# Alternating the blocks without and with output on each core of a gated delta-rule transformer layer

### What is the reference?

```python
h = adaln(x, g_norm_mix, shift_m, scale_m)          # modulation = silu(c) @ w_ada + b_ada
p = h @ w_in                                        # 1024 -> 3592
gate_b, gate_c, h_conv, q, k, v, z, a, bt = split(p)
ya = gate_b * causal_depthwise_conv(gate_c * h_conv, conv_w_mix)       # 3 taps
ya = rms_norm per group of 64, times g_conv_out
q, k, v = split(silu(causal_depthwise_conv([q, k, v], conv_w_qkv)))    # 4 taps
q, k = l2_normalize(q), l2_normalize(k)             # 4 heads of 128
o = chunked_gated_delta_rule(q, k, v, g_dec, beta)  # state [4, 128, 128], carried from token to token
y = concat([ya, rms_norm(o, g_dn_out) * silu(z)]) @ w_out
x = x + gate_m * y
h = adaln(x, g_norm_ffn, shift_f, scale_f)
x = x + gate_f * ((silu(h @ w_gate) * (h @ w_up)) @ w_down)            # hidden 2816
out = adaln(x, g_norm_final, shift_o, scale_o)
```

### What does the change do?

The blocks of a sequence go to its two cores in turn. A core runs pre block, block with output, pre block, and so on (`full(b)` is `b % 2 == 1`), 8 pairs in all. Every second block of x is now `x_pre`, and the mask is applied after block 0.

- In a pair (b, f = b+1), with p = b-1: the projections of b are beside the transposes of p's output; the output projection of p beside the convolutions of b; the projections of f beside the scalars of b; z of f and the first 8 of 22 hidden tiles of p's feed-forward part, with their part of the down projection, beside the delta rule of b; the rest of the feed-forward part beside the delta rule of f, as are the norms of the next two blocks.
- The down projection is split: its first third is added to X by itself.
- q, h and c of a pre block are not projected. Their last tokens, which f's convolutions need, come from the last 8 columns of the pre block's normed input (`h1tail`), by 3 x 32 matmuls of 8 columns in f.
- k and v weights are loaded through the ring for every block from 2 on, the pre blocks too.
- The 16 modulation steps, 72 casts (48 before, some halved) and 60 folds (30 before, of half the size) are placed in pairs 0 and 1. Modulation weights land in pieces of 1 MB.
- Ring loads are placed by a pass over the steps (`place_loads`), each behind the last use of the slot's old contents.

```diff
-    x_v = [x_pre.rearrange("(n t p) d -> n p t d", t=NT, p=P)[i] for i in range(nblk_pre)]
-    x_v += [x_own.rearrange("(n t p) d -> n p t d", t=NT, p=P)[i] for i in range(nblk_own)]
+    x_v = [(x_own if b % 2 else x_pre).rearrange("(n t p) d -> n p t d", t=NT, p=P)[b // 2] for b in range(NB)]
...
         def full(b):
-            return b >= nblk_pre
+            return b % 2 == 1
...
+        def place_loads(steps):
+
+            first, last = {}, {}
+            for i, step in enumerate(steps):
+                for key in keys_of(*step):
+                    first.setdefault(key, i)
+                    last[key] = i
...
+                else:
+                    at = last[plan[n - NSLOT]]
+                if key[:2] in (("o", 1), ("d", 1)):
+                    at = max(at, steps.index(("fold", NFOUT if key[0] == "o" else NFOLD)))
...
+        def ffn_first(b):
+            out = [(s, b, J) for J in range(8) for s in ("ffn_g", "ffn_u")]
+            return out + [("ffn_down", b, hf, 0, tt) for hf in range(2) for tt in range(NT)]
...
+            casts = [("cast", i) for i in range(72)]
+            folds = [("fold", i) for i in range(NFOLD + 1)]
+            late = []
+            for b in range(0, NB, 2):
+                f, p, last = b + 1, b - 1, b + 2 == NB
+                begun = b == 0
+                if begun:
+                    yield from ada_later(weave(proj_kv(b), norm_steps(f, 0), casts[:8], ada_steps([4])))
+                    yield from ada_later(weave(conv_steps(b), norm_T_steps(f, 0), casts[8:16], ada_steps([5])))
+                    yield from ada_later(weave(proj_kv(f), scal_steps(b), ada_steps([6, 7]), casts[16:24]))
+                    yield from ada_later(weave(z_steps(f), chunk_steps(b, 3), ada_steps([8, 9, 10, 11]), folds[:8], casts[24:28]))
+                    yield from ada_later(weave(conv_steps(f), ada_steps([12]), folds[8:12]))
+                    yield from ada_later(weave(hc_steps(f) + branch_steps(f), scal_steps(f), casts[28:34], folds[12:17]))
+                    more, casts = [("gap",)] * 4 + ada_steps([13, 14, 15]) + [("gap",)] * 8, casts[34:]
+                    extra = [casts[:14], [("gap",)] * 28 + folds[17:24]]
+                else:
+                    op = [("out_proj", p, tt) for tt in range(NT)]
+                    yield from [("x_load", p, 1, tt) for tt in range(NT)]
+                    yield from weave(proj_kv(b), [("o_T", p, c) for c in range(NT)] + late)
+                    yield from weave(op, conv_steps(b), norm_T_steps(f, 0))
+                    first = b == 2
+                    yield from weave(proj_kv(f), scal_steps(b), norm_steps(p, 1), *([casts[14:24], folds[24:30]] if first else []))
+                    part = z_steps(f) + ([] if first else ffn_first(p))
+                    yield from norm_T_steps(p, 1)
+                    yield from weave(part, chunk_steps(b, 3), *([casts[24:], folds[30:42]] if first else []))
+                    yield from weave(conv_steps(f), *([folds[42:46]] if first else []))
+                    yield from weave(hc_steps(f) + branch_steps(f), scal_steps(f), *([folds[46:54]] if first else []))
+                    more = (ffn_first(p) if first else []) + ffn_rest(p)
+                    extra = [folds[54:] + [("gap",)] * 60] if first else []
+                    late = [("final_x", p, 3)]
+                nxt = [] if last else norm_steps(b + 2, 0) + [("gap",)] + norm_T_steps(b + 2, 0) + [("gap",)] * 2 + norm_steps(b + 3, 0)
+                yield from norm_later(ada_later(weave(more, chunk_steps(f, 3), [("gap",)] * 2 + nxt + [("gap",)] * 2, *extra)))
...
+            def tails(t, wt):
+                for j in range(4):
+                    for kc in range(8):
+                        pe.matmul(t[:, j * 8:j * 8 + 8], lhsT=wt[:, kc, j * P:(j + 1) * P], rhs=h1tail[:, kc, :], start=(kc == 0),
+                                  stop=(kc == 7))
```

More of the change, by code:

```diff
@@ L194, in emit @@
         xr = arena[:, u0 + 5184:u0 + 7232].rearrange("p (a b) -> p a b", a=2)
[L195 to L200, removed]
+        kT, ktok, v, M = (carve(1024, BF) for _ in range(4))
         qT, W, T, Q, attn = (carve(1024, BF) for _ in range(5))
@@ L208, in emit, with acts, silus, ada_stage @@
         osq = Erow
[L209 to L214, removed]
+        e0 = aoff[0]
+        aoff[0] += 3072
+        act0 = arena[:, e0:e0 + 2048].bitcast(BF).rearrange("p (a b) -> p a b", a=8)
+        act1 = arena[:, u0:u0 + 3584].bitcast(BF).rearrange("p (a b) -> p a b", a=14)
+        act0_first = arena[:, u0 + 3584:u0 + 5632].bitcast(BF).rearrange("p (a b) -> p a b", a=8)
+        sl = arena[:, e0 + 2048:e0 + 3072].rearrange("p (a b) -> p a b", a=2)
+        sl_first = arena[:, u0 + 5632:u0 + 6656].rearrange("p (a b) -> p a b", a=2)
+        gate = arena[:, e0:e0 + 1024]
+        fold_src = [arena[:, e0 + 1024 + 512 * i:e0 + 1536 + 512 * i] for i in range(2)]
+        fold_dst = [arena[:, e0 + 2048 + 256 * i:e0 + 2304 + 256 * i].bitcast(BF) for i in range(2)]
+        tmp = arena[:, e0 + 2560:e0 + 3072].rearrange("p (a b) -> p a b", a=4)
+        assert aoff[0] <= 32320, aoff[0]
+        def acts(b, J):
+            return act1[:, J - 8, :] if J > 7 else (act0_first if b == 1 else act0)[:, J, :]
+        def silus(b, i):
+            return (sl_first if b == 1 else sl)[:, i % 2, :]
+        def ada_stage(u):
+            i = u % 4 if u < 8 else u % 2
+            t = X.rearrange("p a b -> p (a b)")[:, 2048 * i:2048 * i + 2048] if i < 2 else ring_all[:, i, :].bitcast(F32)
+            return t.rearrange("p (a b) -> p a b", a=4), stage_in[i]
         def xtile(f, tt):
@@ L298, in wdn_src, with weight @@
             return wdn_bf[r0:r0 + n * P, hf * 512:(hf + 1) * 512].rearrange("(k p) c -> p k c", p=P), n, 512
+        G_B, G_C, G_H, G_Q, G_K, G_V, G_Z = range(7)
+        def weight(key):
+            kind, b = key[:2]
+            if kind == "pj":
+                t = key[2]
+                return win_src((G_Q, G_K, G_V)[t]), cast_k if t else cast_a, lambda: pj_mm.at(b, t, 3)
+            if kind == "z":
+                return win_src(G_Z), cast_z, lambda: z_mm.at(b, 3)
+            if kind == "h":
+                return win_src(G_H), cast_a, lambda: h_mm.at(b, 3)
+            if kind == "c":
+                return win_src(G_C), cast_a, lambda: c_mm.at(b, 3)
+            if kind == "b":
+                return win_src(G_B), cast_a, lambda: gb_mm.at(b, 3)
+            if kind == "o":
+                src = wout_bf[:, key[2] * 512:(key[2] + 1) * 512].rearrange("(k p) c -> p k c", p=P), 8, 512
+                return src, NFOUT - 1, lambda: op_mm.at(b, 3, key[2])
+            if kind == "d":
+                return wdn_src(key[2], key[3]), NFOLD - 1, lambda: fd_mm.at(b, key[2], key[3], 3)
+            J = min(NHC, key[2] * 4 + 4) - 1
+            return wgu_src(key[2], kind == "u"), cast_g[key[2] // 2], lambda: (fu_mm if kind == "u" else fg_mm).at(b, J)
@@ new lines, in keys_of @@
+        def keys_of(step, b=None, *at):
+            if step == "proj":
+                return [("pj", b, at[0])] if b > 1 or at == (0, 0) or (b == 1 and at[0] == 0) else []
+            if step in ("z_gate", "proj_h", "proj_c", "gate_b"):
+                return [({"z_gate": "z", "proj_h": "h", "proj_c": "c", "gate_b": "b"}[step], b)]
+            if step == "out_proj":
+                return [("o", b, 0), ("o", b, 1)]
+            if step in ("ffn_g", "ffn_u"):
+                return [(step[4], b, at[0] // 4)]
+            return [("d", b, at[0], at[1])] if step == "ffn_down" else []
@@ L318, in plan_out @@
[L318 to L337, removed]
@@ L338, in emit @@
-        plan_out(NB - 1)
-        plan_ffn(NB - 1)
+        def place_loads(steps):
[4 more added lines that the diff above has]
+                    last[key] = i
+            plan.extend(first)
+            slot_of.update((key, n) for n, key in enumerate(plan))
+            after = {}
+            for n, key in enumerate(plan):
+                if n < NSLOT:
+                    at = steps.index((("conv_v", 0, 3), ("conv_v", 0, 3), ("proj", 1, 1, 3), ("proj", 1, 2, 3))[n])
+                else:
+                    at = last[plan[n - NSLOT]]
+                if key[:2] in (("o", 1), ("d", 1)):
+                    at = max(at, steps.index(("fold", NFOUT if key[0] == "o" else NFOLD)))
+                assert at < first[key], (n, key)
+                after.setdefault(at, []).append(("wload", n))
+            return [x for i, step in enumerate(steps) for x in [step] + after.get(i, [])]
@@ L359, in chunk_steps @@
             seq += [("st_p", b), ("st_v", b), ("st_s", b)] + ([("st_o", b)] if full(b) else [])
-            out = [("gap",)] * 5 + [("lane", b, i) for i in range(5)] + [("lane_out", b), ("lane_T", b)]
-            out += [("gap",)] * (8 if full(b) else 6)
-            lanes, out = out, []
+            out = [("gap",)] * 5 + [("lane", b, i) for i in range(5)] + [("lane_out", b), ("lane_T", b)] + [("gap",)] * 8
```

(139 more changed lines are left out.)

530 lines of the change are left out of this document (206 added, 324 removed).

### What does the profiler show before the change?

One profiled execution on the slowest core, in us unless ns is written; L12 is line 12 of the kernel. 1 busy time (PEld: TensorE's weight loads), 2 busy tenths in 40 slices (PEclk: granted clock), 3 DMA queues, 4 the chain that ended last, 5 costly groups with the idle time before them and its releaser, 6 DMA issues.

```text
span 2798.1 us, 49246 instructions; the slowest of 8 cores (2644.6 to 2798.1 us)
## 1 busy us (share of the span) xinstructions
PE 2509.3 (90%) x16040; PEld 1323.2 (47%) x16040; DVE 1322.5 (47%) x2785; ACT 984.7 (35%) x1661; POOL 282.8 (10%) x572
## 2 busy tenths in 40 slices
PE   4877888777968999999999999999999999999898
PEld 2444544445535544544545454454445444544343
DVE  1146666656665445356345535524442454245412
ACT  1444443455434522522532352252225222521310
POOL 3111000110011101010110110101010101100100
PEclk9889988888979999999999999998878887888787
DMA  8766666665433254443644535453443434233433
GB/s 195 169 137 156 172 153 150 137 143 162 119 86 106 71 175 136 152 144 118 192 118 149 175 100 154 133 176 103 130 154 101 124 119 151 95 113 102 147 106 113
DMA packets 382162, 380.30 MB, mean 136 GB/s; under 512 B 110128, under 2 KB 335664, under 8 KB 381920
## 3 DMA queue, kind: packets, MB, share of 16 engines
q1 hardware_dynamic: 371680, 355.77, 42.1%
q0 software_dynamic: 10240, 21.38, 5.8%
HBM read 364.42 MB, written 52.95 MB: 149 GB/s over the span
## 4 chain that ended last, share of the span: by engine, by line
PE 73%; DVE 8%; DMA 8%; issue 6%; ACT 2%; SPq 1%; POOL 1%; DVEq 0%; ACTq 0%; POOLq 0%
PE ps L586 33%; PE ps L861 11%; PE ps L832 4%; PE ps L592 4%; PE ps L565 3%; PE ps L627 3%; PE ps L575 2%; PE ps L638 2%; DMA ring<-w_ada 2%; DMA arena<-w_down 1%; PE ps L718 1%; DMA ring<-wout_bf 1%; PE ps L736 1%; DMA arena<-b_bc 1%; PE ps L799 1%
## 5 line engine op out<-in xcount | busy, mean ns | idle before, releaser
L586 PE MATMUL ps<-arena,ring 128*128 128x512 bf16 x2816 | 697.5, 408 | 6.6 <-DMA ring<-wgu_bf 5.1
L586 PE MATMUL ps<-h1T,ring 128*128 128x512 bf16 (+1 forms) x1888 | 443.7, 388 | 22.2 <-DVE h1T L1256 9.3
L586 PEld LDWEIGHTS ps<-arena,ring 128*128 128x128 bf16 x2816 | 284.6, 103 | 352.6 <-issue 205.7
L861 PE MATMUL ps<-ring,arena 128*128 128x512 bf16 x1408 | 371.1, 417 | 0.0
L586 PEld LDWEIGHTS ps<-h1T,ring 128*128 128x128 bf16 x1888 | 183.1, 102 | 224.4 <-issue 82.3
L1800 ACT ACTIVATE arena<-ps 128x512 f32<-128x512 f32 x176 | 104.7, 597 | 489.4 <-PE ps L586 489.3
L1578 DVE TENSOR_TENSOR arena<-ps,arena 128x512 bf16<-128x512 f32 x176 | 121.5, 690 | 297.2 <-PE ps L586 282.4
L861 PEld LDWEIGHTS ps<-ring,arena 128*128 128x128 bf16 x1408 | 142.6, 105 | 164.4 <-issue 103.7
L1464 DVE TENSOR_TENSOR arena<-ps,cmb 128x512 bf16<-128x512 f32 x192 | 131.5, 686 | 112.9 <-PE ps L718 111.4
L1034 POOL TENSOR_TENSOR st<-st,prm 128x1 f32<-128x1 f32 (+2 forms) x192 | 164.5, 857 | 28.7 <-POOL st L1088 0.8
L1268 DVE CAST arena<-ps 128x512 bf16<-128x512 f32 (+1 forms) x82 | 55.6, 679 | 162.9 <-PE ps L586 162.7
(11 more groups left out here) (202 smaller groups left out, 3435.3 us busy)
## 6 DMA issues: line engine op xcount, KB each, us to landing
ring<-wgu_bf SPq DMA_DIRECT2D x80, 1024.0 KB, 7.1
ring<-win_bf SPq DMA_DIRECT2D x59, 1024.0 KB, 7.1
ring<-wdn_bf SPq DMA_DIRECT2D x32, 1024.0 KB, 6.0
xin<-x_own SPq DMA_DIRECT2D x48, 512.0 KB, 8.0
ring<-w_ada SPq DMA_DIRECT2D x10, 2048.0 KB, 13.3
xin<-x_pre SPq DMA_DIRECT2D x32, 512.0 KB, 6.9
ring<-wout_bf SPq DMA_DIRECT2D x16, 1024.0 KB, 12.7
out<-arena SPq DMA_DIRECT2D x32, 512.0 KB, 3.1
```

Source lines behind the costliest of these rows:

```text
L586: mm = pe.matmul(t[:, 0:n], lhsT=wt[:, kc, j * P:(j + 1) * P], rhs=hT[:, kc, c0:TB], start=(kc == 0), stop=(kc == 7))
L861: mm = pe.matmul(psk(("fd", b, hf, tt))[:], lhsT=actT[:, J, tt * P:(tt + 1) * P], rhs=rtile(("d", b, hf, G))[:, j, :], start=(J == 0), sto ...
```

### What were the times without the change?

| | |
|---|---|
| measured, median of 3 | 2671.75 us (2671.11 to 2975.45) |
| profiled execution, slowest core (core 5) | span 2798.1 us, clock 0.892 |
| core 0 in the same execution | span 2653.0 us, clock 0.941 |
| PE busy on core 5 | 2509.3 us (90%), 16040 matmuls |
| DVE, ACT, POOL busy on core 5 | 1322.5, 984.7, 282.8 us |
| DMA moved on core 5 | 380.30 MB, mean 136 GB/s |

### What was expected?

The prediction took TensorE to bound the stages with output, with small idle gaps in the delta rule's chain before them. It summed 2672 - 85 - 25 + 25 + 15 to about 2600 us, 8 times in 10 between 2520 and 2700 us.

### Faster or slower?

Change in run time: +6.7%.

The changed kernel takes 2851.19 us (median; 2847.53 the fastest) against 2672.24 us before: a ratio of 1.0668, 95% interval 1.0649 to 1.0687, so it is 6.7% slower. The forecast was 2600 us.

What follows compares the result with a forecast made beforehand.

Steps and rivals of the forecast that it cites:

- 15 us of new DMA waits: Start, pairs 0 and 1: setup transfers and TensorE's work nearly balance, so only 15 us of new waits are added.
- a sum of full DMA time: Start, until the first feed-forward part ends: setup and loads for four blocks need 520 us, about 620 at share 0.84.
- 590 us of TensorE's work: Start: TensorE has about 590 us of work until the first feed-forward part ends, nearly balancing the DMA time.
- The risk that the forecast named: Pairs 0 and 1 at share 0.6: transfers take 870 us, kernel ends near 2750; slower by over 2% given 0.12.
- the forecast's other terms: Whole kernel: 2672 us less 85 for idle time and 25 for clock, plus 25 for small matmuls.
- three quarters of it away in six blocks: Delta rule of pre blocks: dense work beside it removes three quarters of TensorE's idle time in six of eight, about 85 us.
- 630 us of the stage without output: Pre stage before the change: read as seven pre blocks, with TensorE busy 516 of 630 us and 114 us idle.
- 25 forecast for the clock: Pre blocks' work: clock 0.99 rather than 0.86 for its dense part, about half, gives some 25 us back.
- The tail matmuls: Blocks with output: 96 matmuls of 8 columns per block at about 32 ns each cost 25 us in all.

### Why was the prediction wrong?

The forecast was 2600 us; the kernel takes 2851 us. Point by point:

- **Main cause: one-time transfers brought to the front.** The kernel before spread weight casts, folds and modulation loads over eight blocks without output, 770 us at a DMA share near 0.6, and they cost next to nothing: with nearly all of them left out it took 2683 us against 2673 us, and at equal clock its cores gained 12 us (2656 to 2644). The changed kernel needs them by the end of its second pair. Without them it fell from 2851 to 2713 and 2725 us, and its first block was out at 737 us and not at 894. The forecast had counted 15 us of new DMA waits; the measured price is about 130 us, of 179 us lost. This is the step that failed worst.
- **Why it was mis-sized.** The forecast compared a sum of full DMA time (520 us, or 620 us at a share of 0.84) with 590 us of TensorE's work, and let the two overlap fully. The two sums were near: 572 us of full DMA time (0.64 of 894) and 588 us of TensorE's work (its busy time with the transfers left out). The overlap failed. TensorE was idle 260 of the first 894 us, while the DMA share in those 894 us was 0.64 and not 0.84. Both resources stood by turns: the modulation's matmuls waited 61 us for weights (13.5 us with the transfers left out), VectorE waited 76 us for fold loads, and SyncE's queue stood 215 us for folds. The wait for the delta rule's first merge, behind small transfers through HBM that share that queue, was 67 us and fell to 45. The risk that the forecast named, pairs 0 and 1 at the old share, had the right form and nearly the right place: 870 us to the end of the second pair's feed-forward work against 894 measured. But it was given as an unlikely case, and its 2750 us do not follow from its terms: 870 in place of TensorE's 590 us adds 280 us to the forecast's other terms (2587 us), about 2865. That this would have been near 2851 is in part luck, as it leans on a gain of 85 us in idle time that did not come.
- **Mostly volume, not the order of one wait.** Leaving out casts alone gained 76 to 84 us. VectorE's wait for fold loads halved with it, from 76 to 38 us, though every fold load was kept. SyncE's queue also waited 17 us less for casts, so not all of the gain need be volume. Leaving out folds alone gained 35 us; the rest of 130, some 15 us, would be the modulation loads, if the parts add (that part was not run alone). Moving every fold one step away from its load gained nothing, nor did keeping at most two casts in flight. In the first, VectorE then waited for the fold's stores, and SyncE's queue still stood 174 us of the 215; in the second, VectorE's wait for loads fell only from 76 to 61 us. The Trainium skill, "DMA: Bandwidth & Descriptors", section "Queues, rings and completion order", says that each DMA engine takes packets from its queues in turn. The trace agrees as far as it goes: with 17 casts issued from 563 us on, a fold load issued at 561 us took 26.3 us, and such loads (of `w_down`) had a median of 4.2 us over the first 894 us.
- **The idle time of blocks without output hardly shrank.** The forecast took three quarters of it away in six blocks, 85 us, since dense feed-forward work now stands beside them. It read 630 us of the stage without output as seven such blocks; they hold nearly eight, of 79 us each. Before, TensorE was idle 14.0 us in such a block with modulation matmuls beside it (55.8 us in four blocks) and 20.1 us in one without (40.2 in two). In the changed kernel a pair has 24.1 us idle (96.4 in four) and a block with output alone had 8.7 before (34.9 in four), so 15.4 us remain: about 5 us less per block than in one without modulation, 28 us in six, where 85 were forecast. TensorE now waits at other points of the same chain. Its waits in four steady pairs of the changed kernel, core 3 (us in total, times, longest):

```profile
PE ps L755 <- DVE arena L1453: 22.8, 8, 5.1
PE ps L796 <- DVE arena L1491: 13.6, 12, 2.6
PE ps L755 <- DVE arena L1528: 12.9, 4, 3.2
PE ps L719 <- DVE rowsT L1363: 11.5, 4, 2.9
```

  L755 waits for the base that comes back from small transfers through HBM, and L796 and L719 for short VectorE steps. Two delta-rule chains per pair still meet fixed places in TensorE's order where nothing else is queued ahead.
- **The work of a block without output got a little shorter.** It took 78.5 us before, with no modulation beside it, and 70 us in a pair. TensorE's busy time for it fell from 58.4 us (116.8 in two blocks) to 54.4 us ((1117.6 - 900.1) / 4), at a clock of 0.96 and not 0.84 of 2.4 GHz. That is 4 us a block, 24 us in six, against 25 forecast for the clock; with the idle time it makes 9 us a block, some 53 us in six. But the clock of the first 894 us fell to 0.82, and was 0.90 in the first 737 us once the transfers were gone: TensorE's busy time there went from 634 to 588 us for the same instructions. So about 46 of the 157 us by which the start grew through the transfers is TensorE running slower between its waits, and 110 us are the waits.
- **The tail matmuls** (columns of the block before, 96 per block with output) were forecast at 25 us in all. In the changed kernel's chain 32 of them take 0.78 us, 2.3 us per block with output and 19 us in eight:

```profile
346.71 0.78 PE ps L622 x32
```

  No run took them out; they show no wait of their own.

What stays open: without the one-time transfers the alternating order is still 31 us slower than the kernel before without them, by the slowest core (2713 against 2683 us), and about 55 us at equal clock (2699 against 2644). So the transfers do not explain the whole loss. By the traces TensorE is then idle 149 of the first 737 us, where blocks 0, 1 and 2 have no feed-forward work beside their delta rule, and the matmuls of the modulation stand beside two blocks and the start of a third, where they stood beside five. Before, they cost next to nothing: a block without output took 79.3 us with them and 78.5 us without. No run took either of these away.

### What carries over to other kernels?

A stage that looks wasteful may be what hides the one-time work. Before removing or moving it, ask what else is done under it, and run the kernel without that work, in the old and the new order: one pair of runs gave the main cause here, and showed how much it leaves over. Compare that pair on cores at the same clock. Two resources that are busy 71% and 64% of a stretch, and wait for each other in order, need not add up to one that is full; forecast such a stretch by the share that it has shown under load, not by the best that it has reached. Count the blocks of a stretch by an instruction that each block has once, before dividing by their number. And dense work beside a latency chain only fills the gaps that the fixed order puts it into: count idle time per block after the change and not the dense work added.

### What did the runs show of the hardware?

- The clock of the start was lower the more of it TensorE stood idle: 0.82 with 260 us idle (first 894 us, all transfers), 0.86 with 243 (to 842 us, without the folds'), 0.88 with 202 (to 801 us, without casts), 0.90 with 149 (to 737 us, without these and the modulation's). Between 560 and 630 us of the changed kernel, with TensorE busy 27 of 70 us, it was 0.64:

```profile
560.00:630.00 70.00, 26.77 (x220) 14.37 (x218) 23.05 (x52) 13.91 (x19) 10.95 (x22) 0.64 0.80 160
```

- In the same 70 us the DMA engines were at a share of 0.80, well above the 0.64 of the whole start: a stretch in which the DMA engines were busiest is one in which TensorE did worst.
- A stage of blocks without output whose DMA share went from 0.58 to 0.23 became no shorter: seven of its blocks took 555.5 us with the transfers and 558.9 us without, on the same core. So here a share near 0.6 did not mean that DMA set the time.
- The same blocks took 79.3 us each with modulation matmuls beside them (TensorE busy 65.3 us a block) and 78.5 us with none (58.4 us busy): their length did not hang on TensorE's work.
